# Second layer's attention output as plain fp32 products, taps dealt anew, one conv-output split moved, opening reordered

**Profiler page.** The page is one execution under the profiler, slowest core; times in us unless marked ns, Lnnn a source line. Parts: engine busy times, 40 slices in busy tenths (PEclk is TensorE's granted clock), DMA queues, the critical chain, the costliest instruction groups (busy, mean ns, idle before and its releaser), DMA issues.

```text
span 2555.1 us, 34969 instructions
## 1 busy us (share of the span) xinstructions
PE 2387.9 (93%) x12864; PEld 1966.6 (77%) x12865; DVE 1826.6 (71%) x1951; ACT 1411.1 (55%) x1348; POOL 0.7 (0%) x8
## 2 busy tenths in 40 slices
PE   6998899998999998978896999999999999999997
PEld 4886567786877886956786888888888888888886
DVE  3577979644222344778955888898989898989896
ACT  4234733524334325355444676767777777777774
POOL 0000000000000000000000000000000000000000
PEclk9999999998999998989996999999999999999999
DMA  8333023333443233521444999999999999999994
GB/s 257 132 99 115 1 78 120 122 107 100 133 147 125 86 92 125 198 99 51 160 154 151 331 359 346 352 341 356 341 349 345 345 358 333 361 336 360 338 360 165
DMA packets 338951, 557.53 MB, mean 218 GB/s; under 512 B 9920, under 2 KB 177600, under 8 KB 338880
## 3 DMA queue, kind: packets, MB, share of 16 engines
q1 hardware_dynamic: 338880, 556.57, 61.7%
HBM read 555.49 MB, written 1.05 MB: 218 GB/s over the span
## 4 chain that ended last, share of the span: by engine, by line
PE 47%; DVE 10%; ACT 3%; issue 1%; DVEq 0%; ACTq 0%
PE ps L1456 32%; PE ps L1805 12%; DVE conv L1075 2%; DVE w_lo L1366 2%; DVE w_lo L887 1%; PE ps L1766 1%; DVE x L1390 1%; PE ps L1790 1%; ACT w_hi L815 1%; DVE nbias L1141 1%; ACT w_hi L516 1%; ACT normed L582 0%; ACT h_hi L585 0%; DVE e_hid L1377 0%; DVE prob L1157 0%
## 5 line engine op out<-in xcount | busy, mean ns | idle before, releaser
L1366 DVE TENSOR_TENSOR w_lo<-moe_raw,w_hi 128x2048 fp32r<-128x2048 f32 x252 | 575.4, 2289 | 65.0 <-ACT w_hi L815 58.6
L815 ACT ACTIVATE w_hi<-moe_raw 128x2048 fp32r<-128x2048 f32 x216 | 413.8, 1919 | 140.8 <-PE ps L1456 96.6
L1456 PE MATMUL ps<-w_hi,xe_hi 128*128 128x512 f32 x1008 | 399.5, 396 | 11.7 <-DVE w_lo L1366 6.7
L887 DVE TENSOR_TENSOR w_lo<-raw,w_hi 128x2048 fp32r<-128x2048 f32 x106 | 242.7, 2290 | 213.5 <-ACT w_hi L516 213.0
L1456 PE MATMUL ps<-w_lo,xe_hi 128*128 128x512 f32 x1008 | 393.7, 391 | 0.0
L1456 PE MATMUL ps<-w_hi,xe_lo 128*128 128x512 f32 x1008 | 393.5, 390 | 0.0
L1456 PE MATMUL ps<-h_hi,w_hi 128*128 128x512 f32 (+1 forms) x864 | 326.9, 378 | 42.2 <-DVE w_lo L887 33.2
L1366 DVE TENSOR_TENSOR w_lo<-raw,w_hi 128x2048 fp32r<-128x2048 f32 x126 | 288.6, 2291 | 54.8 <-ACT w_hi L815 26.9
L1456 PE MATMUL ps<-h_lo,w_hi 128*128 128x512 f32 (+1 forms) x864 | 318.3, 368 | 0.0
L1456 PE MATMUL ps<-h_hi,w_lo 128*128 128x512 f32 (+1 forms) x864 | 317.4, 367 | 0.0
L1075 DVE SCALAR_TENSOR_TENSOR conv<-zpad,dw,conv 128x512 f32<-128x512 f32 (+1 forms) x480 | 260.6, 613 | 0.0
(11 more groups left out here) (274 smaller groups left out, 3509.1 us busy)
## 6 DMA issues: line engine op xcount, KB each, us to landing
moe_raw<-in_w_moe_down SPq DMA_DIRECT2D x126, 1024.0 KB, 6.9
moe_raw<-in_w_moe_gate SPq DMA_DIRECT2D x108, 1024.0 KB, 6.8
raw<-in_w_moe_up SPq DMA_DIRECT2D x108, 1024.0 KB, 6.8
raw<-in_w_in SPq DMA_DIRECT2D x44, 1024.0 KB, 5.2
ada_raw<-in_w_ada SPq DMA_DIRECT2D x40, 1024.0 KB, 7.0
raw<-in_w_moe_gate SPq DMA_DIRECT2D x18, 1024.0 KB, 7.6
moe_raw<-in_w_moe_up SPq DMA_DIRECT2D x18, 1024.0 KB, 8.0
raw<-in_w_ff_gate SPq DMA_DIRECT2D x11, 1024.0 KB, 5.3
```

Of the source, the lines that this page charges most:

```text
L815: nc.scalar.activation(moe_parts(slot_)[0], moe_slot(slot_), ACT.Copy).then_inc(hi_done, 1)
L887: V.tensor_tensor(w_lo[s][:], raw[:, s, :], w_hi[s][:].bitcast(f32), ALU.subtract).then_inc(lo_done, 1)
L1366: V.tensor_tensor(lo, moe_slot(slot_), hi.bitcast(f32), ALU.subtract).then_inc(lo_done, 1)
L1456: ins = mm(out, lhs, rhs, start=first and a == 0, stop=last and a == len(parts) - 1)
```

**Old kernel.**

| | before |
|---|---|
| median of 3 runs | 2559.4 us (2554.93 to 2560.18) |
| profiled execution, own time | 2556.9 us |
| its span | 2555.1 us |
| granted TensorE clock, mean | 0.969 |
| PE busy | 2387.9 us (93%) |
| DVE busy | 1826.6 us (71%) |
| ACT busy | 1411.1 us (55%) |
| `w_lo` splits of dense chunks (L887) | 106 of 2290 ns |
| `w_hi` copies of dense chunks (L516) | 106 of 1909 ns |
| loads of `w_in` chunks, issue to landing | 5.2 us (median) |

**Task.**

```python
for l in range(DEPTH):                       # DEPTH = 2
    hx = modulate(rmsnorm(x, g_mix[l]), sh1, sc1)      # shifts and scales from silu(c) @ w_ada[l]
    px = hx @ w_in[l]                        # a, g (conv), q, k, v, gates
    attn_x = latent_attention(qx, k_all, v_all)
    conv_x = conformer_conv(...)             # GLU, depthwise conv of 31 taps, LayerNorm, silu, @ w_conv_o
    ga, gc = jnp.split(jax.nn.sigmoid(p[..., OFF_GATE:]), 2, axis=-1)
    x = x + gt1 * ((ga * (attn_x @ w_attn_o[l]) + gc * conv_x) @ w_out[l])
    ...                                      # layer 0: dense SwiGLU; layer 1: top-2-of-8 routed SwiGLU
```

**Change tried.** The attention output of the second layer (`PLAIN`) multiplies the fp32 weights in `raw` with an fp32 copy of the attention result, with neither `w_hi`/`w_lo` nor `o_lo`. Its `raw` slots are freed by `mm_done`, as are those of the first pair of ga. The second layer's taps move from kv and ga to attn_o. The split of the second conv-output chunk is issued inside the z loop, in both layers. In the opening, x is loaded in two halves of channels from one array, the first weight chunks are loaded ahead of the modulation chunks, the mean is formed before the first modulation pair, modulation steps stand ahead of some `unit` multiplications, and the third chunk gets buffers of its own (`w_hi_2`, `w_lo_2`).

```diff
-            {"ag_a": {1: ((0, 1, 8),)}, "q": {0: ((0, 8, 16),), 1: ((1, 1, 9),)}, "kv": {0: ((0, 16, 23), (1, 9, 20))},
-             "attn_o": {0: ((0, 23, 31), (1, 20, 24)), 1: ((1, 24, 31), (2, 16, 21))},
-             "ga": {0: ((2, 21, 31),), 1: ((3, 16, 31),)}})
+            {"ag_a": {1: ((0, 1, 8),)}, "q": {0: ((0, 8, 16),), 1: ((1, 1, 9),)}, "kv": {0: ((0, 16, 20), (1, 9, 14))},
+             "attn_o": {0: ((0, 20, 31), (1, 14, 21)), 1: ((1, 21, 31), (2, 16, 21), (3, 16, 20))},
+             "ga": {0: ((2, 21, 31),), 1: ((3, 20, 31),)}})
+PLAIN = ("attn_o", DEPTH - 1)
...
-            def load(name, l, i, wait=True):
+            def load(name, l, i, wait=True, freed=lo_done):
...
-                        sp.wait_ge(lo_done, n + (s - 1))
+                        sp.wait_ge(freed, n + (s - 1))
...
+                    load(name, l, 0, wait=False)
                     for m in range(ADA_FIRST):
-                        if m == 2:
-                            load(name, l, 0, wait=False)
                         ada_load(0, ada_first_chunk(m), ada_first[:, m], ada_first_loaded[m])
...
+                if (name, l) == PLAIN:
+                    for i in range(chunks // 2):
+                        load(name, l, i, freed=mm_done if i else lo_done)
+                        load_beside(name, l, i)
+                    continue
+                if BASE[name, l] == BASE[PLAIN] + COUNT[PLAIN]:
+                    load(name, l, 0, freed=mm_done)
+                    load_beside(name, l, 0)
+                    first = 1
...
@@ scalar engine, opening
-                    act.wait_ge(x_loaded, 32)
                     act.wait_ge(fills, 3)
-                    squares(normed, x, TOK, sq_done)
-                    ada_copy(0, 0)
-                    ada_copy(1, 1)
+                    for k in range(KT):
+                        act.wait_ge(x_halves[2 * k // KT], 16)
+                        nc.scalar.activation(normed[:, k, :], x[:, k, :], ACT.Square).then_inc(sq_done, 1)
                     root(0, TOK)
                     for s in range(2):
                         split(s, s, 0, first=True)
+                    ada_copy(0, 0)
+                    ada_copy(1, 1)
                 norm(2 * l, l, TOK, 0, normed)
+                if l == 0:
+                    act.wait_ge(raw_loaded[0], 32)
+                    nc.scalar.activation(w_hi_2[:], raw[:, 0, :], ACT.Copy).then_inc(hi_done, 1)
+                    ada_copy(ADA_FIRST, "early")
...
@@ scalar engine, z loop
                     nc.scalar.activation(z_hi[:, k, 0:T], conv[:, k, 0:T], ACT.Copy).then_inc(z_hi_done, 1)
+                    if k == KT - 3:
+                        split(n0 + 5, 1, n0 // 2 + 2)
...
@@ vector engine, opening
-                scales(0)
                 make_diag(std_done, 1, T).then_inc(diag_done, 1)
...
                 for b in range(KT // 2):
-                    if b:
-                        scales(b)
+                    scales(b)
                     for k in (2 * b, 2 * b + 1):
+                        if b == 0:
+                            unit(KT // 2 + k)
                         dve.wait_ge(h_hi_done, k + 1)
                         V.tensor_tensor(h_lo[:, k, 0:T], normed[:, k, 0:T], h_hi[:, k, 0:T].bitcast(f32), ALU.subtract).then_inc(h_ready, 1)
                     if b == 0:
-                        for k in range(KT // 2, KT):
+                        for k in range(KT // 2 + 2, KT):
                             unit(k)
+                dve.wait_ge(hi_done, 3)
+                V.tensor_tensor(w_lo_2[:], raw[:, 0, :], w_hi_2[:].bitcast(f32), ALU.subtract).then_inc(lo_done, 1)
...
@@ vector engine, z loop
                         V.tensor_tensor(z_lo[:, b, 0:T], conv[:, b, 0:T], z_hi[:, b, 0:T].bitcast(f32), ALU.subtract).then_inc(z_ready, 1)
+                        if b == KT - 2:
+                            split(n0 + 5, 1)
...
@@ tensor engine
             pe.wait_ge(consts_loaded, 4 * 16)
-            ada_pair(0)
             pe.wait_ge(fills, 3)
             mean(sum_done, 1, TOK, norm_bank(0), ms_done)
             spread(diag_done, 1, TOK, norm_bank(0), spread_done)
+            ada_pair(0)
...
-                pe.wait_ge(o_lo_done, (l + 1) * HP)
-                phase("attn_o", l, by_feature(o_hi, o_lo, T))
+                if ("attn_o", l) == PLAIN:
+                    pe.wait_ge(o_hi_done, (l + 1) * HP)
+                    for i in range(COUNT[PLAIN] // 2):
+                        for s in range(2):
+                            pe.wait_ge(raw_loaded[s], (BASE[PLAIN] // 2 + i) * 16 + 16)
+                            pe.wait_ge(evac[s], BASE[PLAIN] // 2 + i)
+                            w = as_chunk("attn_o", raw[:, s, :])
+                            for a in range(2):
+                                for k in range(KT):
+                                    ins = mm(ps[:, 2 * s + a, 0:T], w[:, k, a * P:(a + 1) * P], o_plain[:, k, 0:T], start=k == 0, stop=k == KT - 1)
+                            ins.then_inc(mm_done, 1)
+                            if s:
+                                ada_turn(ada_number("attn_o", l, i), "late")
+                            else:
+                                ada(ada_number("attn_o", l, i))
+                else:
+                    pe.wait_ge(o_lo_done, (l + 1) * HP)
+                    phase("attn_o", l, by_feature(o_hi, o_lo, T))
```

More of the change, by code:

```diff
@@ L187, in build @@
         o_hi = at("o_hi", r4, [P, KT, TOK], f32r)
+        o_plain = at("o_plain", r4, [P, KT, TOK])
         gate_c = at("gate_c", r4, [P, KT, TOK])
@@ L204, in build @@
         ada_first = at("ada_first", r2, [P, ADA_FIRST, CHUNK])
+        w_hi_2 = at("w_hi_2", r3, [P, CHUNK], f32r)
+        w_lo_2 = at("w_lo_2", r3 + 8 * KB, [P, CHUNK], f32r)
         w_hi_3 = at("w_hi_3", top, [P, CHUNK], f32r)
@@ L260, in build @@
         evac = [sem("evac0"), sem("evac1")]
-        c_loaded, consts_loaded, x_loaded, fills = (sem(n) for n in ("c_loaded", "consts_loaded", "x_loaded", "fills"))
+        c_loaded, consts_loaded, fills = (sem(n) for n in ("c_loaded", "consts_loaded", "fills"))
+        x_halves = [sem(f"x_half{a}") for a in range(2)]
         cs_zeroed, cs_done = sem("cs_zeroed"), sem("cs_done")
@@ L437, in _ @@
                 if BASE[name, l] == 0:
-                    sp.dma_start(x[:, :, 0:SEQ], A["x_t"].rearrange("(k p) t -> p k t", p=P)).then_inc(x_loaded, 16)
-                    sp.dma_start(x[:, :, SEQ:TOK], A["ctx_t"].rearrange("(k p) t -> p k t", p=P)).then_inc(x_loaded, 16)
+                    for half in range(2):
+                        k = slice(half * KT // 2, (half + 1) * KT // 2)
+                        sp.dma_start(x[:, k, :], A["x_all"][:, k, :]).then_inc(x_halves[half], 16)
                     for dst, nm in ((ident, "ident"), (vecs, "vecs"), (b_ada, "b_ada"), (strip_sum, "strip_sum")):
                         sp.dma_start(dst[:], A[nm]).then_inc(consts_loaded, 16)
+                    load(name, l, 0, wait=False)
                     for m in range(ADA_FIRST):
-                        if m == 2:
-                            load(name, l, 0, wait=False)
                         ada_load(0, ada_first_chunk(m), ada_first[:, m], ada_first_loaded[m])
@@ L448, in _ @@
                         sp.dma_start(dst[:], A[nm]).then_inc(late_loaded, 16)
-                with sp.Fori(1 if BASE[name, l] == 0 else 0, chunks // 2) as i:
+                first = 1 if BASE[name, l] == 0 else 0
+                if (name, l) == PLAIN:
[7 more added lines that the diff above has]
+                    first = 1
+                with sp.Fori(first, chunks // 2) as i:
                     load(name, l, i)
@@ L522, in phase, with body @@
                 last = (name, l) == LAST_PHASE and stop == pairs
-                def body(i, more=True):
+                def body(i, more=True, second=True):
                     n = n0 + 2 * i
-                    if not (isinstance(n, int) and n == 0):
+                    if second and not (isinstance(n, int) and n == 0):
                         split(n + 1, 1, n0 // 2 + i)
                     evacuate(i, n, 0)
-                    if more:
+                    if more and not (isinstance(n, int) and n == 0):
                         split(n + 2, 0, n0 // 2 + 1 + i)
                     j = ada_number(name, l, i)
-                    if j is not None:
+                    if j is not None and not (isinstance(n, int) and n == 0):
                         ada_copy(j, ada_place(name))
                     evacuate(i, n + 1, 1)
-                if n0 == 0 or name == "ffn_down":
-                    body(start)
+                if n0 == 0 or name in ("ffn_down", "conv_o"):
+                    body(start, second=name != "conv_o")
                     start += 1
+                if n0 + 2 * stop == BASE[PLAIN] and name == "ag_b":
+                    body(start, more=False)
+                    return
                 if stop - last > start:
@@ L713, in _ @@
```

(49 more changed lines are left out.)

**Estimate beforehand.** The prediction took DVE to set the pace from the second layer's attention to its gates, with the routed experts unchanged. Savings of 7.5 + 4 + 6 = 17.5 us off 2559.4 gave about 2542 us, range 2533 to 2551.

**After the run.** The kernel needs nearly the same time, 0.49% less.

The changed kernel takes 2547.0 us (median of 5 runs, 2541.5 to 2550.0) against 2559.4 us before (2554.9 to 2562.4). The ratio is 0.9951, with a 95% interval of 0.9937 to 0.9965: 12.4 us faster. The profiled execution took 2550.0 us and its span is 2548.1 us, so the two traces differ by 7.0 us only; where the missing 5 us went is part of what follows.

The account below looks back on a forecast made before the run.

Parts of the forecast that it names:

- The opening: Start of the trunk: moved modulation steps and early mean save 3 us, spare third-chunk buffer 3 us, together 6 us.
- The attention part of the second layer: Second layer, attention to gates: fewer kv taps and no attention-output splits, net 7.5 us saved.
- attention output to the gates: Second layer: DVE loses splits but gains taps, TensorE slows by 5 us, gate chunks wait for loads; 1 us worse.
- Kv to the end of attention: Second layer, kv to attention-output start: taps 4.0 us, ag_b split 2.20 us, o_lo subtractions 2.4 us; 8.6 us saved.
- DVE sets the pace there: Second layer, attention to gates: DVE work was taken to set the time, for a net 7.5 us saved.
- Conv output: Both layers: no split pause before the second chunk (1 us left) and perhaps a higher clock; 2 us each, 4 in all.
- The slower rival: Unhidden fp32 loads and late gate weights cost 15 us, opening loses 5 us; about 2565 us, chance of slower 0.03.

**Why the prediction was right in direction and range, and which step missed.**

Measured: 2547.0 us against 2559.4, where 2542 us (2533 to 2551) was predicted. The main cause of the gain is the opening: with the opening alone put back, the kernel took 2552.6 us, a ratio of 0.9990 to the kernel before, where the full change has 0.9951. The opening is thus about 10 of the 12.4 us (5 to 15 by the two intervals, an estimate). The attention part of the second layer, which was to bring most, brought about 2 us. That the total fell into the range is in part luck: the opening brought 3 to 4 us more than its price, and the step "attention output to the gates" lost 3 to 8 us more than its own.

**The opening, predicted 6 us, measured 9.4 us in the traces and 10 us in the runs.** Both terms were right in size. The stretch to the first modulation add of the second pair, where the earlier mean and the modulation steps moved ahead of the `unit` multiplications were to act, became 3.4 us shorter (3 predicted). The next one, with the spare buffers for the third weight chunk, lost pauses of 1.80 and 1.44 us and became 3.6 us shorter (3 predicted). No run puts these parts back one by one, so the share of each is argued from the traces. Left out was what the clock does behind those pauses: the next stretch of 26.19 us, in which TensorE has no pause at all, took 23.72 us, because the granted clock was 1.00 and not 0.91. With the opening put back it was 0.90 and 26.41 us again, and all six traces with the new opening have 23.7 us at 1.00. The prediction priced this part from a row that reads 16.75 of 20 us busy at clock 0.83. Such a row prices the stretch itself and not the one behind it.

**Kv to the end of attention, predicted 8.6 us, measured 8.7 us.** The step held: 115.0 us became 106.2. Two other traces of the same code, one of the old and one of the new form, have 113.3 and 104.8, again 8.5 apart. How it divides is less sure. The taps were priced at 4.0 us; with the old taps put back alone the stretch grew by 1.1 to 2.6 us.

**Attention output to the gates, predicted 1 us worse, measured 8.7 us worse, and 4 to 5 us worse in traces where the clock stayed up.** This step failed: "DVE sets the pace there". In the attention output it did not do so even before. TensorE went through the four chunks, 26.6 us up to the first ga product, with one pause of 0.41 us, and DVE waited 2.40 us for TensorE at the first modulation add (timelines of PE and DVE before):

```profile
1215.10 0.39 PE L1456 MATMUL ps<-o_hi,w_hi 128*128 128x256 f32 x1 [0.41 <-DVE w_lo L887]
```

```profile
1207.93 0.16 DVE L932 TENSOR_TENSOR mods<-ps,b_ada 128x4 f32<-128x4 f32 x1 [2.40 <-PE ps L1555]
```

Only behind it, at the gate chunks, did TensorE wait for DVE's splits, 1.1, 0.6, 2.1, 0.5 and 4.2 us. After the change TensorE's own share grew, and the first ga product comes 34.2 us behind the first fp32 product: 7.6 of the 8.7 us. Four chunks take 7.1 us each where they took 6.0; the prediction had this 5 us, and set it off against DVE time that was not on the path. Its terms (8.8 us of splits gone, 10.3 us of taps more, 3.2 us fewer in ga, 5 us of products) add to 3.3 us worse, with the wait for the late loads unpriced, and not to 1. Two kernels show that TensorE sets the pace. With 26 taps fewer in attn_o DVE waited 7.8 and 6.2 us for TensorE, and the stretch from the first product to the conv-channel sum was 83.0 us, no shorter than the change's 82.3 (before: 73.6). With half of the fp32 products left out and all taps kept, it fell to 74.6 us.

The rest is the hand-over to ga. The first ga chunk was loaded and copied by 1212.33 us, but DVE's program has its split behind the taps and a modulation add that waits for TensorE. So it ran from 1214.42 us, when TensorE had just ended the fp32 products. The second chunk's split came 8 us later, as its slot is freed only by the last fp32 chunk and the load and the copy follow that. The timeline of PE in the changed kernel shows the first pause:

```profile
1216.84 0.57 PE L1506 MATMUL ps<-h_hi,w_hi 128*128 128x256 f32 x1 [2.53 <-DVE w_lo L922]
```

and the windows of exactly this ga chunk show the clock, in the changed kernel and then in the kernel with the opening put back, whose pause before it is 2.53 us too:

```profile
1216.84:1225.50 8.66, 8.66 (x52) 8.53 (x54) 2.29 (x1) 3.19 (x2) 0.00 (x0) 0.65 0.89 312
```

```profile
1221.77:1228.30 6.53, 6.01 (x48) 5.80 (x48) 0.88 (x1) 3.62 (x3) 0.00 (x0) 1.00 1.07 372
```

The same code behind the same pause took 8.7 us at a clock of 0.65 (mostly the lower level, 1.2 GHz) or 6.0 us at 1.00 (2.4 GHz). With the second layer's old taps it took 7.4 us at 0.79, again behind 2.53 us:

```profile
1214.41:1221.79 7.38, 7.38 (x52) 7.25 (x56) 1.53 (x1) 3.20 (x2) 0.00 (x0) 0.79 1.02 354
```

The chunk explains 2.7 of the 4 us between the first two of these traces. The Trainium skill, "TensorE: Matmul & The Clock Gate", Part 1 on the clock gate, says that what the gate looks at is not aligned with the kernel's start, so that the same kernel spends more or fewer products at the low clock from run to run. The rows above agree that the number changes between executions; they do not show the reason. Moving the first ga split forward removed the pause and the low clock of that chunk and won nothing (0.9949): the next product waited 2.60 us for a modulation chunk whose load was queued behind the late weight loads.

So the attention part nets 0 us in the changed kernel's profiled execution (188.6 us from kv to the sum in both kernels) and 4 to 5 us in two others of the same code (183.2 and 183.5). By the runs it is 2 us: with the old attention output and the old taps the kernel took 2546.2 us, 0.9959 against 0.9951, with overlapping intervals.

**Conv output, predicted 4 us for both layers.** The moved split took away the pause of 3.48 us before the second chunk, but delayed the `z_lo` subtractions, which made pauses of 1.18 and 1.56 us in the first chunk: 0.7 us less idle, where 1 us was predicted. The rest of the gain is clock, 0.92 and not 0.79. From the first z product to the modulation add of that pair the second layer went from 23.9 to 20.5 us, and the first layer gained 0.3 to 0.5 us: nearly 4 us, but not 2 and 2. Another trace with the move, that with the old attention output, has 23.1 us at 0.85, so the second layer's gain is 0.8 to 3.4 us. With the move undone the kernel still took 2545.2 us (0.9948), and the intervals neither show nor exclude 4 us. This stays open; the scatter of the first layer (980.7 to 985.0 us for the same code) is as large as the effect.

**What the sum missed.** The traces' terms with the clock up add to about 9.4 + 4.5 + 3.9 = 18 us, close to the 17.5 predicted; the runs give 12.4, and 16 at most by their interval. Those terms are the best case: the attention part is 0 us and the conv output of the second layer 0.8 us in traces with a lower clock, and the clock differs from one execution to the next. That this is the whole gap is not shown. In the profiled executions the first layer beyond its opening took 978.9 us before and 985.0 us after with all but one split the same; without these 6.1 us the two traces would differ by 13 us, as the medians do by 12.

**The slower rival.** It held that the fp32 weights would not load behind the products, for 15 us, and that the opening would lose 5 us. Its terms add to 2567 us, not to the 2565 that were given. It did not happen: the four fp32 chunks follow each other with 0.5 us of waiting, the first gate chunks wait 2.5, 1.7 and 2.1 us, and the opening gained.

**What to carry to other kernels.**

When work is taken off an engine that is held to set the pace, first see by the waits that it does, and then cost the stretch again with every other engine as the pace-setter: here TensorE's own 7.1 us chunks set the pace at once, and DVE time saved beyond that point was worth nothing. A buffer that is freed by its last reader and not by an early copy makes its load late, and here also the loads that stand behind it in the same program for other buffers (2.60 us of waiting for a modulation chunk). A pause of TensorE costs its own length and sometimes as much again in the full stretch behind it: 3.2 us of pauses in the opening came with 2.5 us in the next stretch, and a pause of 2.53 us with 2.7, 1.4 or 0 us. So a pause ahead of a long busy run is worth removing even when it is short.

**What the runs showed of the hardware.**

At the full clock an fp32 product of 128x128 by 256 columns is two rows in the trace and takes 0.44 us (7.1 us for 16), against 0.122 us for an fp32r product of the same shape (5.85 us for 48): 3.6 times as much, so three fp32r products (0.37 us) are cheaper on TensorE than one fp32 product. The Trainium skill, "FP8 and Floating Point Precision", TensorE Precision Notes, says that true fp32 makes four passes through the array. By that page, if an fp32r product is one pass, it would be 0.49 us, an estimate from the fp32r row; the trace has 0.44, and the measurement decides.

A pause of 2.5 us before a chunk of 48 products was followed by a clock of 0.65 in one execution (8.7 us for the chunk), of 0.79 in another (7.4 us) and of 1.00 in two more (6.0 us in both). Over the first layer beyond its opening, some 980 us, the same code differed by 4.3 us (980.7 to 985.0) between traces, as much as most of the effects that were to be measured.
